# Hybrid encoder layer on 8 cores: fewer warming matmuls, transfers in another place in the queue, and new orders for pairs 3 to 6

## The diff under test

The warming matmuls go from 20 to 13 (the second number that stood beside them was not used). In the transfer program the loads of the core's own tokens, of its own activations and of the first weights, and the two stores of the embedding product, are issued behind the pair's tokens; the stores also move one pair earlier. On TensorE the first half (of the keys) of the first tile's outer product of pair 2 moves ahead of the turned decays of pair 3. On ScalarE and VectorE pairs 4 to 6 get orders of their own: the log-sigmoid of pair 4 comes ahead of the squares of pair 5, and the squares of the core's own tokens are spread out over pairs 4 to 6.

```diff
--- before.py
+++ after.py
@@ -70,7 +70,7 @@
 
 WHOLE_GATES = 5
 
-WARM_UP, SHORT_IDLE = 20, 4
+WARM_UP = 13
 
 END_IDLE = 4
 
@@ -423,21 +423,21 @@
             for p in range(NPRE - 2):
                 if p + 3 < NPRE:
                     load_xt(p + 3)
+                if 6 <= p < 10:
+                    load_w(p - 6)
+                load_x(p + 2)
+                if p in (0, 1):
+
+                    tiles = slice(4 * p, 4 * p + 4)
+                    for m in range(tiles.start, tiles.stop):
+                        wait_read(sp, f"ple{m}")
+                    sp.dma_start(ple_kept[:, tiles], ple_first[:, tiles]).then_inc(ple_stored, 16)
                 if p in (2, 3):
                     load_tok(p - 2)
                 if p == 4:
                     sp.wait_ge(ple_stored, 32)
                 if p in (4, 5):
                     load_own(p - 4)
-                if 6 <= p < 10:
-                    load_w(p - 6)
-                load_x(p + 2)
-                if p in (1, 2):
-
-                    tiles = slice(4 * p - 4, 4 * p)
-                    for m in range(tiles.start, tiles.stop):
-                        wait_read(sp, f"ple{m}")
-                    sp.dma_start(ple_kept[:, tiles], ple_first[:, tiles]).then_inc(ple_stored, 16)
 
             wait_keys(sp, NPRE - 1)
             sp.dma_start(ka_raw[:], w_ka).then_inc(ka_loaded, 16)
@@ -831,10 +831,14 @@
             outer(1, 1, (1,)).then_inc(m_used, 1)
             logits(3)
             for p in range(FIRST_FULL, NPRE):
-                if p > FIRST_FULL:
+                if p == FIRST_FULL + 1:
+                    outer(p - LAG, 0, (1,))
+                    turn_a(p)
+                if p > FIRST_FULL + 1:
                     outer(p - LAG, 0, (0,))
                     turn_a(p)
                     outer(p - LAG, 0, (1,))
+                if p > FIRST_FULL:
                     outer(p - LAG, 1, (0,))
                     logits(p)
                     outer(p - LAG, 1, (1,)).then_inc(m_used, 1)
@@ -844,6 +848,8 @@
                     own_means()
                 if p < NPRE - 1:
                     keys(p + 1, 1)
+                    if p == FIRST_FULL:
+                        outer(p + 1 - LAG, 0, (0,))
                     turn_decay(p)
             outer(NPRE - 2, 0, (0, 1))
             outer(NPRE - 2, 1, (0, 1)).then_inc(m_used, 1)
@@ -1163,16 +1169,30 @@
             decay(3)
             x_norm(4)
             keys_out(4, 0)
-            for p in range(FIRST_FULL + 1, NPRE):
-                keys_out(p, 1)
-                if p == FIRST_FULL + 1:
-                    a_high(p)
-                    xt_high(5)
-                    own_square(0)
-                    x_high(p - 1, 0)
-                else:
+            keys_out(4, 1)
+            own_square(0)
+            a_high(4)
+            xt_high(5)
+            x_high(3, 0)
+            log_sigmoid(4)
+            x_square(5, 0)
+            x_square(5, 1)
+            decay(4)
+            x_norm(5)
+            x_high(3, 1)
+            keys_out(5, 0)
+            keys_out(5, 1)
+            xt_high(6)
+            a_high(5)
+            x_high(4, 0)
+            for p in range(FIRST_FULL + 2, NPRE):
+                if p > FIRST_FULL + 2:
+                    keys_out(p, 1)
                     x_high(p - 1, 0)
                     a_high(p)
+                if p == STAT_PERIOD:
+                    own_square(3)
+                    own_norm()
                 if p + 1 < NPRE:
                     x_square(p + 1, 0)
                     x_square(p + 1, 1)
@@ -1182,6 +1202,8 @@
                     x_high(p - 1, 1)
                     n_high(KT - 2)
                     n_high(KT - 1)
+                if p == FIRST_FULL + 2:
+                    own_square(1)
                 log_sigmoid(p)
                 if p < NPRE - 1:
                     x_high(p - 1, 1)
@@ -1189,11 +1211,8 @@
                 decay(p)
                 if p + 1 < NPRE:
                     keys_out(p + 1, 0)
-                if FIRST_FULL <= p < STAT_PERIOD:
-                    own_square(p - FIRST_FULL)
                 if p == STAT_PERIOD - 1:
-                    own_square(3)
-                    own_norm()
+                    own_square(2)
                 if p == STAT_PERIOD:
                     own_root()
                     w_high(0)
@@ -1599,12 +1618,22 @@
             scans(3)
             xt_low(5, 0)
             x_low(2, 1)
-            for p in range(FIRST_FULL + 1, NPRE):
+            decayed_keys(3)
+            split_keys(3)
+            a_low(4)
+            logit_parts(4)
+            xt_low(5, 1)
+            xt_high(6, 0)
+            scans(4)
+            x_low(3, 0)
+            xt_low(6, 0)
+            x_low(3, 1)
+            for p in range(FIRST_FULL + 2, NPRE):
                 decayed_keys(p - 1)
                 split_keys(p - 1)
                 a_low(p)
-                if p == FIRST_FULL + 1:
-                    xt_low(5, 1)
+                if p == FIRST_FULL + 2:
+                    xt_low(6, 1)
                 if p < NPRE - 2:
                     xt_high(p + 2, 0)
                 x_low(p - 1, 0)
```

## What the kernel has to compute

```python
n = _rmsnorm(h, norm_w[i])
z = n @ w_in[i]
q, k, v, g_gla, a_low, cb, cc, cu, g_conv = jnp.split(z, idx, axis=-1)
log_a = jax.nn.log_sigmoid((a_low @ w_alpha_up[i] + b_alpha[i])) / GATE_TAU
# per chunk of 64: state = gamma * state + (k * exp(cum_end - cum))^T v;  o = q^T state
o_gla = _gla_chunked(qh, kh, vh, log_a.reshape(b, s, GLA_HEADS, GLA_DK))
y_gla = _rmsnorm(o_gla, gla_norm_w[i]).reshape(b, s, GLA_WIDTH) * jax.nn.silu(g_gla)
y_conv = cb * _causal_depthwise_conv(cc * cu, conv_w[i], conv_b[i]) * jax.nn.silu(g_conv)
h = h + jnp.concatenate([y_gla, y_conv], axis=-1) @ w_out[i]
gate = jax.nn.sigmoid(h @ w_ple_gate[i] + b_ple_gate[i])
h = h + gate * (p[i] @ w_ple[i])
return _rmsnorm(h, final_norm_w)
```

## Baseline

| | us |
|---|---|
| median of 3 runs | 476.42 (476.08 to 476.68) |
| the profiled execution's own time | 476.92 |
| span of the profiled core (core 6) | 475.1 |
| spans of the 8 cores | 472.6 to 475.1 |
| mean granted TensorE clock of the cores | 0.995 to 0.998 |
| TensorE busy / VectorE / ScalarE / GpSimd | 465.5 / 259.3 / 259.7 / 140.2 |
| chain that ended last: TensorE / DMA / VectorE / ScalarE | 92% / 3% / 2% / 1% |
| DMA from 60 to 76 us of the span | 292 GB/s, 98% busy |

### One profiled run, no edit

How to read it: one execution, slowest core, us unless ns; L and a number is a source line. 1 busy time by engine, 2 the same in 40 slices (tenths; PEclk the granted TensorE clock), 3 DMA queues, 4 the chain that set the end, 5 groups by cost and what they waited for, 6 DMA issues and landing times.

```text
span 475.1 us, 7194 instructions; the slowest of 8 cores (472.6 to 475.1 us)
## 1 busy us (share of the span) xinstructions
PE 465.5 (98%) x2806; PEld 412.6 (87%) x2806; DVE 259.3 (55%) x390; ACT 259.7 (55%) x462; POOL 140.2 (29%) x78
## 2 busy tenths in 40 slices
PE   9999998999999999999999999999999999999994
PEld 8998987999999998889898789898889888888894
DVE  4788997888999988643504124116372211104345
ACT  3688888988777765665111322265552222344464
POOL 1000000001011114495300234265646556672400
PEclk9999999999999999999999999999999999999999
DMA  7999999766674215510000224722743332333004
GB/s 176 302 315 268 305 281 315 244 212 222 220 209 157 70 55 167 161 66 12 1 0 1 90 88 125 230 90 86 221 127 97 91 92 88 91 109 103 9 0 178
DMA packets 15474, 67.41 MB, mean 142 GB/s; under 512 B 1744, under 2 KB 3024, under 8 KB 11088
## 3 DMA queue, kind: packets, MB, share of 16 engines
q1 hardware_dynamic: 15440, 66.95, 45.7%
HBM read 62.75 MB, written 4.19 MB: 141 GB/s over the span
## 4 chain that ended last, share of the span: by engine, by line
PE 92%; DMA 3%; DVE 2%; ACT 1%; issue 1%; DVEq 0%; POOL 0%; ACTq 0%; POOLq 0%
PE bank L535 28%; PE bank L536 28%; PE bank L537 28%; DMA x_raw<-x_pre_dram 3%; PE bank L787 1%; PE bank L612 1%; PE bank L737 1%; PE bank L592 1%; PE bank L601 1%; DVE HSQH L1454 1%; PE bank L722 0%; PE bank L697 0%; PE bank L568 0%; DVE HSQL L1319 0%; PE bank L780 0%
## 5 line engine op out<-in xcount | busy, mean ns | idle before, releaser
L481 POOL TENSOR_TENSOR WL<-w_raw,WH 128x1024 fp32r<-128x1024 f32 x38 | 93.6, 2468 | 222.9 <-ACT WH L906 222.9
L535 PE MATMUL bank<-NH,WH 128*128 128x512 f32 (+2 forms) x240 | 80.7, 336 | 0.0
L536 PE MATMUL bank<-NL,WH 128*128 128x512 f32 (+2 forms) x240 | 80.3, 334 | 0.0
L537 PE MATMUL bank<-NH,WL 128*128 128x512 f32 (+2 forms) x240 | 80.1, 334 | 0.0
L535 PE MATMUL bank<-KAH,XTH 128*128 128x272 f32 x224 | 65.3, 292 | 0.0
L536 PE MATMUL bank<-KAL,XTH 128*128 128x272 f32 x224 | 64.9, 290 | 0.0
L537 PE MATMUL bank<-KAH,XTL 128*128 128x272 f32 x224 | 64.6, 289 | 0.0
L906 ACT ACTIVATE WH<-w_raw 128x1024 fp32r<-128x1024 f32 (+3 forms) x44 | 42.3, 978 | 39.8 <-DMA w_raw<-w_tiles_dram 39.8
L535 PEld LDWEIGHTS bank<-NH,WH 128*128 128x128 f32 x240 | 45.2, 188 | 5.2 <-issue 0.3
L537 PEld LDWEIGHTS bank<-NH,WL 128*128 128x128 f32 x240 | 45.2, 188 | 4.9
L536 PEld LDWEIGHTS bank<-NL,WH 128*128 128x128 f32 x240 | 45.3, 189 | 4.7
(11 more groups left out here) (190 smaller groups left out, 981.9 us busy)
## 6 DMA issues: line engine op xcount, KB each, us to landing
w_raw<-w_tiles_dram SPq DMA_DIRECT2D x38, 512.0 KB, 4.4
x_raw<-x_pre_dram SPq DMA_DIRECT2D x13, 1024.0 KB, 6.6
xt_raw<-xt_pre_dram SPq DMA_DIRECT2D x12, 1024.0 KB, 7.2
xo<-x_own_dram SPq DMA_DIRECT2D x2, 1028.0 KB, 12.2
ple_kept<-ple_first SPq DMA_DIRECT2D x2, 1024.0 KB, 16.0
own_tok<-x_tok_dram SPq DMA_DIRECT2D x2, 1024.0 KB, 15.9
wv_raw<-w_v_dram SPq DMA_DIRECT2D x1, 2048.0 KB, 13.6
res<-x_own_dram SPq DMA_DIRECT2D x1, 2048.0 KB, 13.2
```

Of the source, the lines that this page charges most:

```text
L481: pool.tensor_tensor(out_ap, raw_ap, hi_ap.bitcast(F32), ALU.subtract).then_inc(done, 1)
L535: nc.tensor.matmul(out_ap, hi, rhs_hi, start=start, stop=False)
L536: nc.tensor.matmul(out_ap, hi, rhs_lo, start=False, stop=False)
L537: return nc.tensor.matmul(out_ap, lo, rhs_hi, start=False, stop=stop)
```

## On the chip

Run time went down by 0.50%.

The changed kernel takes 473.78 us (median of 20 runs) beside 476.52 us (median of 20 runs of the kernel before): ratio 0.9950, 95% interval 0.9942 to 0.9959. The medians lie 2.7 us apart; the ratio leaves out three executions of a slower state (one after, two before, all above 525 us) and gives 2.4 us. The forecast was 473.1 us.

A forecast was written before the change was run, and what follows sets the result against it. The prediction took TensorE to bound the kernel, busy for 465.5 of 475.1 us. Its terms 1.3 + 0.4 + 1.6 = 3.3 us came off 476.4 us, giving 473.1 us, expected between 471.9 and 475.2 us.

The forecast's parts named there:

- The forecast of 1.3 us from fewer warming matmuls: At the start: products begin about 2.2 us earlier, wait about 0.4 us after two tiles; 1.3 us counted as kept.
- The forecast of 0.4 us from pair 3's decays: On TensorE at pair 3's decays: six outer-product matmuls moved ahead, about 1.4 us of work, cover the 0.43 us wait.
- The forecast of 1.6 us from pair 4's decays: TensorE's 1.67 us wait there: pair 5's tokens go ahead of a 1 MB load, log-sigmoid before their squares; returns 1.6 us.
- The forecast's way to the other side: Embedding store ahead of pair 3's tokens delays them up to 3.6 us; decays wait, ending at 477.5 us; slower 0.05.

## Review

### Why the prediction was right about the time and wrong about one of its three terms

**The main cause.** The gain is that TensorE no longer waits for the turned decays of pairs 3 and 4 and does not come to wait at pair 5 instead: a piece of outer product was moved ahead of pair 3's decays, pair 5's and pair 6's tokens are there when ScalarE comes to them, and ScalarE takes pair 4's log-sigmoid ahead of pair 5's squares. With all of this and the old 20 warming matmuls the kernel took 474.70 us, ratio 0.9940 to the kernel before (0.9916 to 0.9965), and no core waited for decays; the whole change, run again on a second chip, has 0.9934 (0.9911 to 0.9957). How much of the gain belongs to the transfers' new places and how much to the engines' new orders is not shown: with 13 matmuls the new places without the new orders measured 0.9961 (0.9942 to 0.9981) and the new orders without the new places 0.9976 (0.9954 to 0.9997), intervals that overlap.

**The forecast of 1.3 us from fewer warming matmuls was the step that failed.** It had the products start 2.2 us earlier, took off a first wait of 0.4 us, and kept 1.3 us of the 1.8 us that were left. With 13 matmuls alone the kernel took 477.27 us against 477.46 us, ratio 0.9994 (0.9972 to 1.0017), and on the second chip the whole change has 0.9934 with 13 and 0.9940 with 20, which makes the cut worth 0.3 us, not clear of noise. With 13 matmuls alone the first product did start 1.5 us earlier (6.37 against 7.85 us). But the products then stood for weight splits behind DMA: in the whole change on the second chip on all eight cores, 1.0 us in the mean, and with 20 matmuls there on one core alone. With 13 matmuls alone the lead was 0.4 us when the first decays were turned, 36.18 against 36.58 us. What was left went into longer waits for the decays of pairs 3 and 4, 1.67 us instead of 1.37 us as the mean of the 8 cores, because the tokens came no earlier: pair 5's squares, which stood for them on most cores, began at 73.05 us in the mean, before at 73.11. The forecast had the right limit in hand, the key weights that "arrive by DMA only", and put the loss behind the first wait at 0.5 us of 1.8; it was nearly all. It read the arrival times of one core. On others they differ by microseconds (on core 2 of the changed kernel ScalarE stood 2.67 us for the last key weights, until 20.79 us), and the time is that of the slowest core. In the execution profiled for the result six of the eight cores turned the first decays at 35.7 us in the mean, 0.9 us ahead of 36.58, and the two with late key weights at 38.3 and 38.6 us; what the cut was worth in those rounds stays open, as nothing with 20 matmuls and the new queue and orders ran in them.

**The forecast of 0.4 us from pair 3's decays held in its mechanism.** With the old orders the wait of 0.4 us stays on all eight cores; with the outer product moved ahead of them it is gone.

**The forecast of 1.6 us from pair 4's decays was right in its mechanism and too small.** From the decays of pair 2 to those of pair 5 the slowest core before took 93.45 - 56.07 = 37.38 us, and the slowest core of the kernel with all but the warming, which had no wait, 90.88 - 56.14 = 34.74 us: 2.6 us for pairs 3 and 4 together, where the two waits show 2.1 us and the forecast had 2.0. The other half microsecond is not idle time. A core before that waited at pair 3 alone, for 0.42 us, took 35.39 us for the same stretch, 0.65 us more than without waits; the 1.67 us at pair 4 then go with the other 2.0 us. What is left of the difference is busy time of TensorE in that stretch, 35.29 us on the slowest core before, 34.97 us on the core with one wait and 34.74 us without waits, each at a granted clock of 1.00; why it is longer with waits is not shown. That the new queue matters was also right: with the transfers alone put back to their old places the kernel took 476.33 us (ratio 0.9976), and the wait came back as one of 1.75 us at pair 5's decays. By the diff it is the loads of the core's own tokens and own activations that now stand behind the pair's tokens; the first weights still stand ahead of them, and the two stores stood behind them before and are only issued one pair earlier. The Trainium skill's page "DMA: Bandwidth & Descriptors", section "Queues, rings and completion order", says that each DMA engine takes the descriptors of one ring in their order. The trace agrees: with 13 warming matmuls alone pair 5's tokens were issued at 59.85 us and used when they landed at 74.76 us, 14.9 us later, behind the embedding store (47.12 us), pair 6's transposed tokens (53.57 us) and the second own tokens (53.94 us), 1 MB each; the median of that core's 13 loads of pair tokens is 5.2 us from issue to landing.

**The forecast's way to the other side did not come.** It had the embedding store, now issued ahead of pair 3's tokens, delay them in a full queue up to a loss. No core after waited for pair 3's decays. In the two halves from 30 to 40 us the DMA engines of core 5 were busy 72% and 69% in the kernel before, and all of the time after (1.02 and 0.99 in the view), so before the change the queue was not full there, and the store filled a gap.

So it was in part luck that the sum of 3.3 us came near the 2.7 us between the medians (476.52 - 473.78; 2.4 us by the ratio): the term of the warming was too large, 1.3 where 0.3 us were measured, and that of the decays too small, 2.0 where the slowest core gave 2.6 us.

### What to carry to other kernels

Work cut ahead of the first transfer's landing is not time: ask what the engine does next and whether its data is there on the slowest core. Put transfers that feed a recurrence ahead of those whose users can wait, even if the queue is only full for a short while; and when a wait is cured by a new order alone, look whether it turns up one iteration later.

### What the hardware showed that was not expected

A wait on a busy TensorE costs more than itself when its clock falls. With 13 warming matmuls alone core 6 stood 2.33 us for pair 4's decays, and the granted clock was at half for three microseconds right behind that wait. The columns of the rows below are the stretch, its length, TensorE's busy time (x matmuls), the granted clock as a share of 2.4 GHz (0.50 is 1.2 GHz), the DMA share and GB/s:

```profile
81.00:82.00 1.00, 0.41 (x2) 0.81 0.92 320
82.00:83.00 1.00, 1.00 (x6) 0.50 1.08 369
83.00:84.00 1.00, 1.00 (x4) 0.50 0.97 360
84.00:85.00 1.00, 1.00 (x3) 0.50 0.86 287
85.00:86.00 1.00, 1.00 (x7) 0.98 1.15 377
```

By these rows 0.19 + 3 x 0.50 + 0.02 = 1.7 us of full speed were lost, and the core was the slowest of its execution at 476.7 us. Core 4 of the same execution lost its clock in the same place behind a wait of 2.15 us; core 7 stood 2.08 us there and kept 1.00 in every window from 79 to 86 us. With the old orders under the new queue, and 13 matmuls, it happened at the start on core 2, where the products stood 2.18 us for the weight split:

```profile
9.60 0.47 PE L535 MATMUL bank<-PH,WH 128*128 128x512 f32 x1 [2.18 <-DVE WL L1319]
```

The windows of that core behind it:

```profile
11.00:12.00 1.00, 1.00 (x4) 0.50 1.03 162
12.00:13.00 1.00, 1.00 (x4) 0.50 0.96 133
13.00:14.00 1.00, 1.00 (x4) 0.50 0.77 137
```

The Trainium skill's page "TensorE: Matmul & The Clock Gate", section "HAM oscillation — how this bites in real kernels", says that waits for data between groups of matmuls let the clock fall, and that the next group then starts at the lower one; these traces agree that the clock falls behind such waits, which were 2.15 to 2.33 us long on these three cores.

The kernel before paid this too. In its 40 executions that enter the ratios of the experiments 20 of 320 cores had a mean granted clock of 0.994 or less, as the three cores above had; their mean span was 477.1 us, that of the others 473.9 us, and in 13 of the 40 such a core was the slowest. In the executions of the whole change, and of all of it but the warming, that enter the ratios, no core of 304 had so low a clock. The prediction had no term for it. Where the clock fell in these executions is not recorded, so that the longer waits for pair 4's decays brought it down is likely and not shown.

The warming matmuls themselves do not run at an even pace: core 6 before had 4 or 5 records in each half microsecond up to 6.0 us and 7 from there to 8.0 us. The seven that were cut are of the quicker pace: 35% of the count, but 1.73 us (7.06 - 5.33, means of the 8 cores) or a quarter of the time, and 0.25 us each where the forecast had 0.35.
